# Expert blocks in six interleaved streams with six weight slots, in place of four

**Profile.** How to read it: one execution, slowest core, us unless ns; L and a number is a source line. 1 busy time by engine, 2 the same in 40 slices (tenths; PEclk the granted TensorE clock), 3 DMA queues, 4 the chain that set the end, 5 groups by cost and what they waited for, 6 DMA issues and landing times.

```text
span 2951.6 us, 38508 instructions; the slowest of 8 cores (2880.0 to 2951.6 us)
## 1 busy us (share of the span) xinstructions
PE 1984.8 (67%) x11654; PEld 1047.0 (35%) x11654; DVE 1420.0 (48%) x1631; ACT 1153.7 (39%) x1962; POOL 1007.1 (34%) x746
## 2 busy tenths in 40 slices
PE   6444788872858457777478989814986989888000
PEld 1223444431323334444245555502443444444000
DVE  1124499995222647777524344464322333333457
ACT  2233365541100458888545656500221222222122
POOL 1224000000000646666445454412553656553000
PEclk9778899896989689999889999956998999999555
DMA  8446858785994784656577777487999977799898
GB/s 241 140 171 194 128 112 150 150 165 99 190 214 131 186 236 148 180 147 174 140 230 214 218 201 225 129 129 186 255 248 235 265 189 182 181 235 253 269 329 333
DMA packets 220460, 575.48 MB, mean 195 GB/s; under 512 B 38876, under 2 KB 117212, under 8 KB 198760
## 3 DMA queue, kind: packets, MB, share of 16 engines
q0 software_dynamic: 68800, 239.25, 39.4%
q1 hardware_dynamic: 151464, 333.76, 35.3%
HBM read 801.26 MB, written 226.76 MB: 348 GB/s over the span
## 4 chain that ended last, share of the span: by engine, by line
PE 34%; DMA 24%; DVE 17%; issue 12%; ACT 6%; another core or an unknown queue 3%; POOL 2%; SPq 1%; DVEq 1%; ACTq 0%; POOLq 0%
PE ps_bank L1902 8%; DVE sb_acc L777 6%; DMA sb_Wgu<-wgu,sb_widx 6%; DMA out<-sb_of 5%; PE ps_bank L1493 3%; PE ps_bank L1921 3%; DVE sb_mt L1366 3%; DMA sb_wof<-w_out 2%; PE ps_bank L661 2%; PE ps_bank L462 2%; DMA sb_xt<-x 2%; PE ps_bank L850 2%; DMA sb_bq<-tok_s 2%; DVE sb_yz L1621 1%
## 5 line engine op out<-in xcount | busy, mean ns | idle before, releaser
L1902 PE MATMUL ps_bank<-sb_Wgu,sb_hTx 128*128 128x512 bf16 x1536 | 377.0, 402 | 36.8 <-DMA sb_Wgu<-wgu,sb_widx 33.9
L777 DVE SCALAR_TENSOR_TENSOR sb_acc<-sb_pre,sb_cpar,sb_acc 128x4356 f32<-128x4356 bf16 x64 | 304.3, 4755 | 7.1 <-DVE sb_acc L777 0.5
L661 PE MATMUL ps_bank<-sb_uT,sb_wcb 128*128 128x512 bf16 (+1 forms) x1152 | 263.1, 386 | 7.1 <-ACT sb_pre L711 7.1
L1902 PEld LDWEIGHTS ps_bank<-sb_Wgu,sb_hTx 128*128 128x128 bf16 x1536 | 152.7, 103 | 222.7 <-issue 81.3
L1976 DVE TENSOR_TENSOR sb_actb<-ps_bank,sb_sgb 128x512 bf16<-128x512 f32 x96 | 66.4, 691 | 323.0 <-PE ps_bank L1902 210.3
L1967 DVE TENSOR_TENSOR sb_yblk<-ps_bank,sb_g 128x512 f32<-128x512 f32 x192 | 123.5, 685 | 146.4 <-PE ps_bank L1921 88.2
L1921 PE MATMUL ps_bank<-sb_Wd,sb_actT 128*128 128x512 bf16 x768 | 183.1, 382 | 8.0 <-DMA sb_Wd<-w_ed,sb_widx 6.4
L1366 DVE TENSOR_TENSOR sb_mt<-ps_bank,sb_eb 128x1024 bf16<-128x1024 f32 x128 | 156.0, 1219 | 61.3 <-ACT sb_eb L1297 55.2
L661 PEld LDWEIGHTS ps_bank<-sb_uT,sb_wcb 128*128 128x128 bf16 x1152 | 115.0, 102 | 126.1 <-issue 26.6
L1940 ACT COPY sb_hTx<-ps_bank 128x512 bf16<-128x512 bf16 x96 | 56.3, 587 | 250.5 <-PE ps_bank L1891 209.7
L1820 POOL DMA_INDIRECT sb_Wgu<-wgu,sb_widx x96 | 98.6, 1028 | 161.9 <-PE ps_bank L1902 75.5
(11 more groups left out here) (278 smaller groups left out, 4119.1 us busy)
## 6 DMA issues: line engine op xcount, KB each, us to landing
sb_xt<-x SPq DMA_DIRECT2D x64, 512.0 KB, 5.5
wgu<-w_eg POOLq DMA_DIRECT2D x32, 1024.0 KB, 33.5
wgu<-w_eu POOLq DMA_DIRECT2D x32, 1024.0 KB, 12.7
sb_wm<-w_mod SPq DMA_DIRECT2D x12, 2048.0 KB
sb_tabs<-dft_tab SPq DMA_DIRECT2D x4, 4096.0 KB, 22.6
sb_xq<-tok_s SPq DMA_DIRECT2D x16, 1024.0 KB, 8.8
y_s<-sb_yout SPq DMA_DIRECT2D x32, 512.0 KB, 4.1
sb_yt<-y_s SPq DMA_DIRECT2D x32, 512.0 KB, 8.4
```

Source lines behind the costliest of these rows:

```text
L661: mm = pe.matmul(psA[g % 4][:, 0:n], lhsT=wb[:, kc, j * 128:(j + 1) * 128], rhs=uT[:, kc, tok0:tok0 + n], start=(kc == 0), stop=(kc == KC ...
L777: dve.scalar_tensor_tensor(out=ab[:, :], in0=pb[:, tap:tap + CL], scalar=cpar[:, cc, tap:tap + 1], in1=ab[:, :], op0=ALU.mult, op1=ALU.add ...
L1902: mm = pe.matmul(dst[:, :], lhsT=hTb[t % 2][:, kc, :], rhs=Wgu[t % NSTR][:, off + kc * 512:off + (kc + 1) * 512], start=(kc == 0), stop=(k ...
```

**Timings so far.**

| | before |
|---|---|
| time, median of 3 runs | 2953.98 us (2940.83 to 2977.44) |
| the profiled execution: time, span of its slowest core | 2953.18 us, 2951.6 us |
| spans of the eight cores | 2880.0 to 2951.6 us |
| TensorE busy | 1984.8 us (67% of the span) |
| VectorE, ScalarE, GpSimd busy | 1420.0, 1153.7, 1007.1 us |
| first gate/up matmul starts, last one starts | 2033.2 us, 2732.4 us |
| final stage (sum and norm) | from about 2740 us to the end |

**Computes.**

```python
    order = jnp.argsort(e_flat)
    e_s, tok_s, g_s = e_flat[order], tok_flat[order], g_flat[order]
    counts = jnp.bincount(e_flat, length=N_EXPERTS)
    padded = (counts + EXPERT_BLOCK - 1) // EXPERT_BLOCK * EXPERT_BLOCK
    ...
    n_blocks = -(-(n_assign + N_EXPERTS * (EXPERT_BLOCK - 1)) // EXPERT_BLOCK)
    ...
    blk_exp = jnp.minimum(jnp.searchsorted(end_pad, jnp.arange(n_blocks) * EXPERT_BLOCK, side='right'),
                          N_EXPERTS - 1)
    rows = t_pad[row_tok].reshape(n_blocks, EXPERT_BLOCK, d)

    def expert_block(args):
        xb, e = args
        return (jax.nn.silu(xb @ w_eg[e]) * (xb @ w_eu[e])) @ w_ed[e]

    y_rows = lax.map(expert_block, (rows, blk_exp)).reshape(n_rows, d)
```

**Change tried.** The 96 blocks are cut into six streams of 16 in place of four of 24, and each stream has a slot for `Wgu` and one for `Wd`, so six of each in place of four. Six streams have six heads, so two more fetches of each kind can't be skipped. A fetch is still issued when its slot has been read, now for the step six further on. Four `Wgu` slots are still filled during routing; they and six of the row buffers move to the top of the SBUF. The other two `Wgu` slots lie where routing still has tiles, so their first fetches are issued behind the barrier, among the first fetches of rows and down weights. Two of the eight row buffers move to the place of `g12[:, 0, :]`, which the expert stage no longer reads.

```diff
-NSTR = 4
+NSTR = 6
+NEARLY = 4
 NPS = NB // NSTR
...
+        g12_at = -(-nc.sbuf_base // 32) * 32
         g12 = sb("g12", [128, 4, D])
...
         NH, NY = 8, 4
-        Wgu = [nc.alloc_sbuf_tensor_at("sb_Wgu%d" % s, [128, 2 * KC * 512], BF16, offset=route_end + s * 16384) for s in range(NSTR)]
-        hsblk = [nc.alloc_sbuf_tensor_at("sb_hsblk%d" % i, [128, D], BF16, offset=route_end + 65536 + i * 2048) for i in range(NH)]
+        W_at = 229344 // 32 * 32 - NEARLY * 16384 - (NH - 2) * 2048
+        Wgu = [nc.alloc_sbuf_tensor_at("sb_Wgu%d" % s, [128, 2 * KC * 512], BF16, offset=W_at + s * 16384) for s in range(NEARLY)]
+        hsblk = [nc.alloc_sbuf_tensor_at("sb_hsblk%d" % i, [128, D], BF16,
+                                         offset=W_at + NEARLY * 16384 + i * 2048 if i < NH - 2 else g12_at + (i - NH + 2) * 2048) for i in range(NH)]
         with region():
             Wd = [sb("Wd%d" % s, [128, 4 * D], BF16) for s in range(NSTR)]
...
+            Wgu += [sb("Wgu%d" % s, [128, 2 * KC * 512], BF16) for s in range(NEARLY, NSTR)]
...
             pool.wait_ge(s_rt, 109)
-            for t in range(NSTR):
+            for t in range(NEARLY):
                 gather_w(pool, t, Wgu, wgu, d_wgu)
 
         def first_pool(pool):
             pool.wait_ge(d_hz, 16)
             gather_rows(pool, 0)
             for t in range(NSTR):
+                if t >= NEARLY:
+                    gather_w(pool, t, Wgu, wgu, d_wgu)
                 gather_w(pool, t, Wd, wds, d_wd)
                 gather_rows(pool, t + 1)
             for t in range(NSTR + 1, NH):
```

**After the run.** The kernel now needs 0.61% more time.

The changed kernel took 2990.52 us (median of 26 runs, 2960.63 to 3058.3), the kernel before 2971.64 us (median of 26 runs, 2940.83 to 3059.81). The ratio is 1.0061, with a 95% interval of 1.0031 to 1.0090: slower by 0.6%. The medians are taken over all executions, the ratio only over those in which neither die ran slower at a lower granted clock. More runs also put the kernel before 18 us above the median of its first three runs.

What follows compares the result with a forecast made beforehand. The prediction took TensorE to bound the expert stage most of the time, with DMA engines busy 0.89 of it. It summed 2954 - 42 + 16 = 2928 us, a gain of 0.9%, with a range of 2888 to 2962 us.

Steps and rivals of the forecast that it cites:

- The gain of 42 us: Expert stage: two more slots per kind remove 30 us of weight waits and 12 us of slower matmuls.
- 30 us of weight waits: Expert stage: six slots hide the 27.90 us fetch and nearly the 40.20 us one, removing 30 of 40.3 us.
- 12 us of slower matmuls: Expert stage: a block's matmuls take 5.63 us behind a wait, otherwise 3.45; of up to 24 us, 12 are counted.
- TensorE is the bound most of the time: Expert stage: TensorE is busy for 605.60 of 710 us and bounds it most of the time.
- The cost of the extra heads: Expert stage: two more stream heads fetch up to 2 x 3 MB, 28 us of transfer, of which 16 us are charged.
- The prediction's rival: Expert stage bandwidth-bound: slots hide nothing, 28 us of transfer show, rows queue 5 us more; 2987 us, no separate chance given.

**Why the prediction was wrong.**

**The main cause.** In the expert stage the kernel is limited by its traffic for long stretches, and the change added traffic: 4.7 MB of weights per core in the mean. Fetches of that kind, added alone to the kernel before, cost 3.0 to 3.4 us of stage per MB, which makes 14 to 16 us; the four kernels with six streams measured 15.0 us over the two with four and no fetches added. Two profiles of nearly the same program differ by 9 us, so this is agreement and not proof to the microsecond. The whole kernel took 2990.52 us against 2971.64 us, 19 us more.

**A second part: where the bytes fall.** The time is that of the slowest core, and there the bytes alone may fall short. The kernels with added fetches took 0.75% longer for 9.0 MB and 1.70% for 17.6 MB, so 4.7 MB would make 0.4 to 0.5%. The changed kernel took 0.61% longer (0.31 to 0.90%), and in later runs it and its variants took 0.83 to 1.11% longer (intervals that begin at 0.30 to 0.40%). Each interval alone still allows what the bytes make, but all four values lie above it. Core 4 shows what is added. Its stage is cut here after some 24 of the 96 blocks: before, then with six streams, then with four streams and 12.6 MB of fetches added (columns: length, TensorE busy and the other engines, then granted clock, DMA share, GB/s).

```profile
1989.60:2169.60 180.00, 151.72 (x846) 74.58 (x862) 53.70 (x94) 43.42 (x73) 97.90 (x98) 0.93 1.00 265
2169.60:2665.60 496.00, 441.02 (x2519) 218.76 (x2564) 163.82 (x286) 124.45 (x214) 276.57 (x274) 0.95 0.84 213
...
2019.20:2279.20 260.00, 174.29 (x865) 82.06 (x881) 53.87 (x95) 44.31 (x75) 104.75 (x105) 0.82 0.99 238
2279.20:2758.00 478.80, 434.25 (x2500) 217.10 (x2546) 162.48 (x284) 124.68 (x213) 270.23 (x269) 0.96 0.82 211
...
2022.80:2212.80 190.00, 153.69 (x872) 74.80 (x873) 54.24 (x94) 44.13 (x74) 103.25 (x103) 0.93 0.99 254
```

The first quarter of the blocks took 260 us with six streams, against 180 before and 190 with the added fetches (240 to 260 in the other profiles with six streams, 200 in the other one with four streams and nothing added); it moved 62 MB against 48 and 48 (length times GB/s), with the DMA engines busy throughout. The rest of the stage was no longer than before. In six streams the first 24 steps take four blocks of each stream, in four streams six of each, so the new order can bring more fetches that are not skipped to the start, where nothing hides them. So the stage of core 4 grew by 50 us for 9.4 MB, while 12.6 MB added in the old order cost it 37 us (both against the mean of the two four-stream profiles), and from the shortest of the eight cores (2880.0 us) it came level with the slowest (2971.8 us beside 2972.4). No run changed the order alone, so this part is read from the traces and not shown by an experiment.

**The gain of 42 us was the step that failed.** The prediction said that a weight fetch takes a certain time (28 or 40 us where TensorE waited for it), that two more slots give it two more blocks of time, and that 30 us of weight waits and 12 us of slower matmuls behind them would go. It took the time from issue to landing for a property of the fetch. It is time spent in a queue, and it grows with what is put in: on core 3 the median of the gate/up fetches went from 17.7 us to 21.4 us and the longest from 49.3 to 74.8 us, and with two more result buffers, so that less held the issues back, the median was 32.8 us. The weight waits did go, from 65.4 to 6.7 us per core, more than forecast. But the waits for result buffers rose from 1.4 to 65.9 us and those for rows from 11.4 to 17.5 us, and the sum rose from 78.2 to 90.1 us. With six result buffers in place of four, those 65.9 us fell to 1.4 and the weight waits came back at 76.1 us: the sum was 95.1 us and the kernel was no faster. The 12 us of slower matmuls did not go either: TensorE's busy time in the stage was 594.8 us before and 599.2 after in the mean of the cores. On core 3 the gate/up matmuls took 375.1 us before and 359.3 after, but the down matmuls, which now stood behind the new wait, took 187.5 and then 213.3 us. When three kinds of buffers can take the same wait from each other and their sum stays, the wait is not about buffers.

The scatters share GpSimd's one queue with the fetches. The median time of a scatter on core 3 went from 15.5 to 19.2 us and the longest from 50.6 to 71.3 us when more weights were queued ahead of it. The Trainium skill ("DMA: Bandwidth & Descriptors", section "Two DMAs through the same engine are not ordered") says that within one queue of one DMA engine descriptors start in order. The times in the trace fit that; the order of the single descriptors is not in it. VectorE's wait for scatters on core 3 went from

```profile
DVE sb_yblk L1967 <- DMA y_tok<-sb_yblk,sb_sidx: 24.1, 8, 5.6
```

to 247.2 us.

**Why two more steps of prefetch smooth so little.** Three windows of core 3 after the change show the stage's phases (columns: TensorE busy and the other engines, then granted clock, DMA share, GB/s):

```profile
core 3: us, PE busy (x) PEld busy (x) DVE busy (x) ACT busy (x) POOL busy (x), PEclk, DMA share, GB/s
2050.00:2250.00 200.00, 124.20 (x613) 57.54 (x612) 38.56 (x68) 30.12 (x51) 67.40 (x68) 0.81 1.00 240
2350.00:2450.00 100.00, 100.00 (x616) 51.59 (x615) 39.85 (x70) 30.60 (x52) 68.68 (x69) 1.00 0.93 232
2600.00:2700.00 100.00, 100.00 (x619) 51.60 (x618) 39.64 (x69) 30.16 (x52) 67.39 (x67) 1.00 0.65 190
```

For 200 us the DMA engines are busy all the time and TensorE 62% of it; later TensorE is busy for 100 us on end while the DMA engines have 35% to spare. Two more blocks ahead are about 12 us of TensorE's work at its full pace (a block each 5.85 us). They cannot carry transfers over phases of 100 to 200 us. With the six streams kept and the fetches issued four steps ahead again, the stage took 712.5 us against 707.1 and 709.8 in the two profiles of the changed kernel. So depth was worth some 3 to 5 us, less than the 9 us by which two profiles of nearly the same program differ.

The prediction also began with "TensorE is the bound most of the time", from a busy share of 85% over the whole stage (core 7). A share over 710 us hides exactly these phases.

**The cost of the extra heads was charged at 16 us, and the stage measured 15 to 17 us.** The size came out right for the mean core, in part by luck, as the reason for it was partly wrong. Two more streams were said to fetch at most 6 MB more. What counts is how many heads fall inside an expert's run of blocks: the heads at 24, 48 and 72 became heads at 16, 32, 48, 64 and 80, and the growth per core was 0, 3.1, 6.3 or 9.4 MB. Compared core by core (mean of four six-stream profiles against the mean of two four-stream ones), the stage grew by 2.7 us on the core with no more bytes, by 5.9 us with 3.1 MB, by 16.5 us with 6.3 MB and by 49.9 us on the one core with 9.4 MB. That order is what bytes predict; the sizes of single cores scatter too much to read a slope from them, and core 4, the one with 9.4 MB, lost more than its bytes, as said above.

**The prediction's rival**, a queue so short of bandwidth that deeper slots hide nothing, all of the added transfer shows (28 us) and the rows wait 5 us more, was the right mechanism (the rows waited 6.1 us more). It was given too little weight, though the DMA engines were busy for 0.89 of the stage. Its 28 us were too many for the mean core, since fewer bytes were added and each MB cost 3.2 us and not 4.5. That its total of 2987 us lies near the measured 2990.52 us is luck: it forecast 33 us more than the kernel before, and 19 us were measured, from a start that more runs put 18 us higher.

**What stays open.** What limits the transfer rate in these phases, 228 to 273 GB/s in windows of 50 us on core 3 with a DMA share of 1.00 to 1.02, was not tested. The Trainium skill ("HBM Reference", section "Specifications (TRN2)") gives about 358 GB/s per core where both cores of a pair stream. The rate in the stage is well below that, while the final stage of the kernel before, with direct transfers, moved 331 GB/s at a share of 1.00 (core 7, 2800 to 2900 us). So the form of the transfers may matter as well as the memory; no run here separates the two. It was also not tested whether another order of the blocks, with the same bytes, would spare core 4 its long start.

**What to carry to other kernels.**

Before buying prefetch depth, look at the DMA share in windows as long as the phases of the stage, not over the whole stage: where it is 1.00 next to an idle TensorE, more slots mostly move the wait to another buffer, and the bytes that they add cost time (here 3.0 to 3.4 us of stage per MB). Ask for each core how many bytes a new order adds, and also when in the stage they fall, as the slowest core sets the time. A cure is judged by the sum of all the transfer waits, not by the wait that it was aimed at. Splitting a sorted list of blocks into more streams costs one reload for each cut that falls inside a run of the same expert.

**What the runs showed of the hardware.**

A fetch whose indices are all out of bounds moves no weights, but it still puts one small packet for each of its 128 rows into the queue. On core 3 GpSimd's queue carried 68,800 packets in every kernel, with 242.40 MB before, 248.69 after and 261.27 with a head at every eighth block, while the packets under 512 B fell from 38,620 to 38,108 and 37,084: 256 fewer for each pair of fetches that was no longer skipped, which is 128 for each fetch. What these small packets cost was not measured.

Added traffic was cheaper than the stage's mean rate says: 3.0 to 3.4 us of stage per MB, against 4.4 us at the 227 GB/s that the cores moved in the mean. A likely reason, not tested, is that part of it fell into the phases in which the DMA engines had time to spare (a share of 0.65 in the third window above).
